# A hybrid encoder layer with 32 experts: the second norm's weights reordered once, the first expert begun on half of its picked rows, the first refill of a weight slot in quarters

## The edit

Three edits. (1) After its first pieces GpSimd copies `g_ffn` once into (k, f) order, by way of an unused part of `catT`, and back; `norm_rows` then reads `g_ffn` in order, while `x_sb` and the output keep their patterns. (2) The matmuls that pick the first rows signal after four of eight pieces (`early_half`); ScalarE copies the low half then, and the first expert waits for `xT_hi` only ahead of its fifth piece. (3) The first refill of slot 0 sends the first half of gate and up as two quarters, the first of them after a quarter of the first expert's gate and up matmuls. The values that slot 0's loads are waited for grow by 16 accordingly.

```diff
--- before.py
+++ after.py
@@ -373,6 +373,7 @@
         f_sq = sem("f_sq")
         f_rstd = sem("f_rstd")
         f_normed = sem("f_normed")
+        g_turned = sem("g_turned")
         f_turned = sem("f_turned")
         f_lo = sem("f_lo")
         f_hi = sem("f_hi")
@@ -392,6 +393,8 @@
         xT_ps = sem("xT_ps")
         xT_lo = sem("xT_lo")
         xT_hi = sem("xT_hi")
+        early_half = sem("early_half")
+        gate_up_quarter = sem("gate_up_quarter")
         gate_up_half = sem("gate_up_half")
         gate_up = sem("gate_up")
         silu_done = sem("silu_done")
@@ -550,10 +553,21 @@
             sp.wait_ge(routed, 1)
             load_up(2, 2, 0)
 
+            def load_quarter(q, e, quarter):
+                here = slice(quarter * HALF // 2, (quarter + 1) * HALF // 2)
+                for (tensor, at), rows, landed in ((gate_at[q], w_gate, gate_in), (up_at[q], w_up, up_in)):
+                    sp.dma_start(tensor[:, at + here.start:at + here.stop], rows[e][:, here]).then_inc(landed[q], 16)
+
             def refill(q, e, done):
 
+                if done == 1:
+                    sp.wait_ge(gate_up_quarter, 1)
+                    load_quarter(q, e, 0)
                 sp.wait_ge(gate_up_half, done)
-                load_in(q, e, 0)
+                if done == 1:
+                    load_quarter(q, e, 1)
+                else:
+                    load_in(q, e, 0)
                 sp.wait_ge(gate_up, done)
                 load_in(q, e, 1)
                 sp.wait_ge(down_done, done)
@@ -636,6 +650,13 @@
 
             for q in range(NT, 2 * NT):
                 silu_piece(0, q)
+            aside = catT[:, 0:2, :].rearrange("p a t -> p (a t)")
+            pool.wait_ge(tables_in, 7 * 16)
+            pool.wait_ge(x_sq, NT)
+            pool.tensor_copy(aside.rearrange("p (k f) -> p k f", k=NK),
+                             g_ffn[:, :].rearrange("p (f k) -> p k f", k=NK)).then_inc(g_turned, 1)
+            pool.wait_ge(g_turned, 1)
+            pool.tensor_copy(g_ffn[:, :], aside).then_inc(g_turned, 1)
 
             def head(h, ahead):
 
@@ -910,11 +931,13 @@
                                              ALU.mult, ALU.add).then_inc(chunk_s, 1)
 
             def norm_rows(j):
+                dve.wait_ge(g_turned, 2)
                 dve.wait_ge(residual, j + 1)
                 dve.wait_ge(f_rstd, 2 * j + 2)
                 by_lane = lambda row: row.rearrange("p (f k) -> p k f", k=NK)
                 dve.scalar_tensor_tensor(x2[:, j, :].rearrange("p (k f) -> p k f", k=NK), by_lane(x_sb[:, j, :]),
-                                         stat[:, 44 + j:45 + j], by_lane(g_ffn[:, :]),
+                                         stat[:, 44 + j:45 + j],
+                                         g_ffn[:, :].rearrange("p (k f) -> p k f", k=NK),
                                          ALU.mult, ALU.mult).then_inc(f_normed, 1)
 
             leave_piece(0, 0)
@@ -1362,7 +1385,10 @@
             act.activation(done_flag[:, 2:3], cols[:, 0:1], ACT.Silu)
 
             def leave_xT(t):
-                act.wait_ge(xT_ps, t + 1)
+                if isinstance(t, int) and t == 0:
+                    act.wait_ge(early_half, 1)
+                else:
+                    act.wait_ge(xT_ps, t + 1)
                 act.activation(xT[:, 0:NK // 2, :].rearrange("p k s -> p (k s)"), ps[:, 0, :], ACT.Copy).then_inc(xT_lo, 1)
 
             def expert(t, p, first, further=False, last=False):
@@ -1385,6 +1411,7 @@
                 act.activation(ysb[p][0:CAP, 0:F], ps[0:CAP, 6 + p, :], ACT.Copy).then_inc(y_lo, 1)
 
             leave_xT(0)
+            act.wait_ge(xT_ps, 1)
             act.activation(xT[:, NK // 2:, :].rearrange("p k s -> p (k s)"), ps[:, 1, :], ACT.Copy).then_inc(xT_hi, 1)
             act.wait_ge(rows_out, NT * 16)
             for p in range(2):
@@ -1660,6 +1687,8 @@
                     ins = pe.matmul(ps[:, k // 4, k % 4 * P:(k % 4 + 1) * P],
                                     x2[:, j, k * P:(k + 1) * P],
                                     early_place[:, j, :, :].rearrange("p e s -> p (e s)"), start=j == 0, stop=j == NT - 1)
+                if k == NK // 2 - 1:
+                    ins.then_inc(early_half, 1)
             ins.then_inc(xT_ps, 1)
 
             def tables():
@@ -1684,13 +1713,16 @@
 
                 if p == 0:
                     pe.wait_ge(xT_lo, t + 1)
-                    pe.wait_ge(xT_hi, t + 1)
                 pe.wait_ge(*gate_here)
                 pe.wait_ge(*up_here)
                 for k in range(NK):
+                    if p == 0 and k == NK // 2:
+                        pe.wait_ge(xT_hi, t + 1)
                     for n, (tensor, at) in enumerate((gate, up)):
                         ins = pe.matmul(ps[n * CAP:(n + 1) * CAP, 2 + p, :], xT[:, k, p * CAP:(p + 1) * CAP],
                                         tensor[:, at + k * F:at + (k + 1) * F], start=k == 0, stop=k == NK - 1)
+                    if k == NK // 4 - 1 and isinstance(t, int) and t == 0 and p == 0:
+                        ins.then_inc(gate_up_quarter, 1)
                     if k == NK // 2 - 1:
                         ins.then_inc(gate_up_half, 1)
                 ins.then_inc(gate_up, 1)
@@ -1720,6 +1752,8 @@
             def in_slot(q, turn):
 
                 landed = 32 * turn if isinstance(turn, int) and turn < 3 else 16 * turn + 32
+                if q == 0 and not (isinstance(turn, int) and turn < 2):
+                    landed = landed + 16
                 return ((gate_at[q], up_at[q], down_at[q]),
                         ((gate_in[q], landed), (up_in[q], landed), (down_in[q], 16 * turn)))
 
```

## What the kernel has to compute

```python
def rmsnorm(x, g, eps=NORM_EPS):
    xf = x.astype(jnp.float32)
    y = xf * lax.rsqrt(jnp.mean(xf * xf, axis=-1, keepdims=True) + eps)
    return (y * g.astype(jnp.float32)).astype(x.dtype)
...
    h_res = h_res + mix
    h_res = h_res + hier_moe(rmsnorm(h_res, g_ffn[l]), w_gr[l], b_gr[l], w_er[l], b_er[l],
                             w_gate[l], w_up[l], w_down[l])
return rmsnorm(h_res, g_final)

# hier_moe, for every expert of every group, over all tokens:
a = jnp.einsum('nd,edf->nef', xt, w_gate[gi])      # 1024 -> 512
u = jnp.einsum('nd,edf->nef', xt, w_up[gi])        # 1024 -> 512
hid = jax.nn.silu(a) * u * combine[:, gi, :, None] # combine is zero for an expert that was not chosen
y = y + jnp.einsum('nef,efd->nd', hid, w_down[gi]) # 512 -> 1024
```

## Where the time went without the edit

| what | before |
|---|---|
| device time, median of 3 (lowest to highest) | 1024.5 us (1024.0 to 1024.6) |
| the profiled execution: its own time / its span | 1027.5 us / 1025.6 us |
| TensorE matmul busy | 887.8 us (87%) |
| VectorE / ScalarE / GpSimd busy | 466.2 / 235.8 / 216.8 us |
| mean granted TensorE clock | 0.962 |
| reducing 128x1024 with a strided input, VectorE L842 | 1930 ns each |

### Its profile

How to read it: one execution, slowest core, us unless ns; L and a number is a source line. 1 busy time by engine, 2 the same in 40 slices (tenths; PEclk the granted TensorE clock), 3 DMA queues, 4 the chain that set the end, 5 groups by cost and what they waited for, 6 DMA issues and landing times.

```text
span 1025.6 us, 11693 instructions
## 1 busy us (share of the span) xinstructions
PE 887.8 (87%) x3913; PEld 450.7 (44%) x3913; DVE 466.2 (45%) x675; ACT 235.8 (23%) x505; POOL 216.8 (21%) x243
## 2 busy tenths in 40 slices
PE   5998999899988996999968888988888898877783
PEld 3444566457545663576653333333333333332331
DVE  1654698569955996498681111011111111111115
ACT  4124322532253224322211111011111111110112
POOL 1012433234231433163201111110111111011015
PEclk9999999999999998999979999899999999899996
DMA  9922020203020005400889999999999999999975
GB/s 290 360 62 59 3 81 1 82 0 82 0 82 0 0 0 170 164 1 1 335 363 382 426 425 428 424 427 428 425 428 427 427 427 427 426 429 427 428 313 198
DMA packets 69729, 252.72 MB, mean 246 GB/s; under 512 B 14368, under 2 KB 47392, under 8 KB 55872
## 3 DMA queue, kind: packets, MB, share of 16 engines
q1 hardware_dynamic: 64256, 242.17, 58.8%
q0 software_dynamic: 4864, 8.01, 2.1%
q10 hardware_dynamic: 576, 2.10, 0.5%
HBM read 244.26 MB, written 16.78 MB: 255 GB/s over the span
## 4 chain that ended last, share of the span: by engine, by line
PE 57%; DVE 15%; DMA 12%; ACT 6%; issue 6%; SPq 2%; POOL 0%; DVEq 0%; ACTq 0%; POOLq 0%
PE ps L1692 18%; DMA ring<-in_w_up 11%; PE ps L1438 10%; PE ps L1715 9%; PE ps L1447 4%; PE ps L1573 4%; DVE sg L793 4%; PE ps L1531 2%; DVE hid L1139 2%; PE ps L1703 2%; DVE square L813 2%; DVE picked L839 1%; ACT sl L1371 1%; ACT probs L1253 1%; PE ps L1486 1%
## 5 line engine op out<-in xcount | busy, mean ns | idle before, releaser
L1438 PE MATMUL ps<-w_sb,hT 128*128 128x512 f32 x512 | 231.0, 598 | 3.8 <-DMA w_sb<-in_w_in 3.0
L1692 PE MATMUL ps<-ring,xT 128*64 128x512 f32 x704 | 155.2, 593 | 8.9 <-DMA ring<-in_w_up 7.6
L1438 PEld LDWEIGHTS ps<-w_sb,hT 128*128 128x128 f32 x512 | 95.6, 191 | 116.3 <-issue 106.4
L1139 DVE SCALAR_TENSOR_TENSOR hid<-ps,wslot,sl 64x512 f32<-64x512 f32 x33 | 25.0, 756 | 224.8 <-ACT sl L1371 224.7
L704 POOL DMA_INDIRECT pair_rows<-ysb,idx_s x32 | 29.4, 919 | 387.7 <-DVE ysb L1148 387.7
L1692 PEld LDWEIGHTS ps<-ring,xT 128*64 128x64 f32 x704 | 54.6, 137 | 106.6 <-issue 105.2
L660 POOL TENSOR_TENSOR ke<-decay,turned 128x896 f32<-128x896 f32 x32 | 69.4, 2169 | 150.6 <-ACT decay L1275 150.5
L1715 PE MATMUL ps<-ring,hidT 128*64 128x512 f32 x352 | 85.2, 627 | 11.9 <-ACT hidT L1375 11.9
L1148 DVE COPY ysb<-ps 64x512 f32<-64x512 f32 x32 | 22.2, 692 | 157.9 <-PE ps L1715 157.9
L1692 PE MATMUL ps<-extra_gate,xT 128*64 128x512 f32 x176 | 77.4, 592 | 4.0 <-DMA extra_rest<-in_w_up 4.0
L1692 PE MATMUL ps<-extra_rest,xT 128*64 128x512 f32 x176 | 77.5, 593 | 0.0
(11 more groups left out here) (228 smaller groups left out, 1109.8 us busy)
## 6 DMA issues: line engine op xcount, KB each, us to landing
ring<-in_w_down SPq DMA_DIRECT2D x22, 2048.0 KB, 27.5
ring<-in_w_gate SPq DMA_DIRECT2D x18, 2048.0 KB, 26.1
ring<-in_w_up SPq DMA_DIRECT2D x18, 2048.0 KB, 31.0
extra_rest<-in_w_down SPq DMA_DIRECT2D x10, 2048.0 KB, 25.8
w_sb<-in_w_in SPq DMA_DIRECT2D x64, 256.0 KB, 4.6
extra_gate<-in_w_gate SPq DMA_DIRECT2D x8, 2048.0 KB, 24.7
extra_rest<-in_w_up SPq DMA_DIRECT2D x8, 2048.0 KB, 29.3
ring<-in_w_gate SPq DMA_DIRECT2D x8, 1024.0 KB, 9.5
```

The source lines that it names most:

```text
L1139: dve.scalar_tensor_tensor(hid[p][CAP:P, :], ps[CAP:P, 2 + p, :], wslot[CAP:P, p, :], sl[p][CAP:P, :], ALU.mult, ALU.mult).then_inc(hid_do ...
L1438: ins = pe.matmul(ps[:, j % 2, :], hT[:, k, j * P:(j + 1) * P], w_sb[:, (2 * k + n) * 512:(2 * k + n + 1) * 512], start=k == 0, stop=k == ...
L1692: ins = pe.matmul(ps[n * CAP:(n + 1) * CAP, 2 + p, :], xT[:, k, p * CAP:(p + 1) * CAP], tensor[:, at + k * F:at + (k + 1) * F], start=k == ...
```

## Expected

The prediction took the stream of expert weights to bound the kernel from the first expert on. Only the norm counted: 1024.5 - 0.4 = 1024.1 us, range 1022.9 to 1025.2 us, with 0.89 for within 0.2%.

## Measured

The kernel needs nearly the same time, 0.46% more.

| what | before | after |
|---|---|---|
| device time, median (lowest to highest) of 6 | 1024.5 us (1023.8 to 1025.6) | 1028.7 us (1028.2 to 1030.7) |
| ratio, 95% interval | | 1.0046 (1.0036 to 1.0057) |
| the profiled execution: its time / its span | 1027.5 / 1025.6 us | 1030.7 / 1028.8 us |
| GpSimd busy | 216.8 us | 219.9 us |
| mean granted TensorE clock | 0.962 | 0.955 |

The change made the kernel 4 to 5 us slower, or 0.46%.

The account below looks back on a forecast made before the run.

Parts of the forecast that it names:

- The stream of weights sets the end, and its start moves with the order of the experts: From the first expert on: expert weights stream at 426 to 429 GB/s; time moves with when that stream becomes continuous.
- Starting the first expert on half of its rows gives nothing: Ahead of the first expert's matmuls: removes at most 1.22 us, taken back by later waits for weights; counted 0.
- The second norm keeps its time, as one of its operands is still strided: Norm ahead of the last logits: x_sb still strided, norm keeps 1.9 to 2.1 us; gain 0.2 to 0.5, at best 1.1 us.
- The quarters send nothing earlier, so they count as zero: Slot 0's first refill: the order of the experts is the wait that ends last, so quarters send nothing earlier.
- The copies on GpSimd cost a few tenths: Near the start of the first head: the two reordering copies on GpSimd may cost a few tenths of a us.
- the way to the slower side: Smaller transfers and the copies beside VectorE's first head cost 2.3 us over the norm's gain: 1026.8 us; slower, chance 0.04.

## Afterwards

### Why the prediction was wrong

The cause of the measured 0.46% is two costs, with no gain against them. GpSimd's two copies of the norm's weights fell beside VectorE's cast of a 128x2048 table just ahead of the first head; that cast is on the chain of waits and went from 1.63 to 3.08 us. The reordering alone made the kernel 0.19% (0.10 to 0.29%) slower, and with the same copies 40 us earlier, where the cast took 1.63 us again, 0.03% (-0.09 to 0.15%). Sending the first half of the first refill as quarters slowed the stream of weights just as it began again: 286 to 295 GB/s in its first 11 us, for 323 to 340 in the kernels that refill in halves. Alone this cost 0.15% (0.06 to 0.25%). With the copies moved and the halves put back, the rest of the change measured 1.0000 (0.9991 to 1.0009) of before. The parts, timed apart from the change, sum to about 0.35% and the change has 0.46% (0.36 to 0.57%); the intervals meet, so a small third part is neither shown nor excluded.

Step by step:

- **The stream of weights sets the end, and its start moves with the order of the experts: right.** From 560 to 900 us it runs at 426 to 427 GB/s before and after (single slices of before have 424 to 429). The one load that is held back until the order is known is issued right after VectorE's last routing step in both (538.46 after 538.28 us; 539.70 after 539.51 us). A first refill cut by partitions, which ran at 217 GB/s for 8 us, made the kernel 0.59% slower.
- **Starting the first expert on half of its rows gives nothing: right.** The 1.22 us ahead of the first expert went away, and alone the edit measured 1.0001 (0.9989 to 1.0013).
- **The second norm keeps its time, as one of its operands is still strided: right, but the sum had a gain for it all the same.** It took 2079 ns for 2086 ns, where an operation of the same form and size with everything in order takes 1276 ns. The clue was a reduction of a single strided input of that size at 1930 ns. The Trainium skill, SBUF — State Buffer, under "Door 1: The DMA port swizzle", says in a note that a read which goes to a new line of 16 bytes each time pays for it; the steps here are 32 bytes, and the trace agrees. The 0.4 us that the sum took off for it did not come.
- **The quarters send nothing earlier, so they count as zero: the first half is right, the second is where the sum failed.** All four went out in a row from 541.02 us on. But a transfer that isn't issued earlier is not free if it is smaller: this term was 0 in the sum and measured 1.5 us alone (0.6 to 2.5). Most of it can be seen in the stream: the quarters alone moved 295 GB/s in its first 11 us, for 323 to 340 in the kernels with halves. That is 0.3 to 0.5 MB less, and takes 0.7 to 1.2 us at the later rate of 427 GB/s. The Trainium skill, DMA: Bandwidth & Descriptors, under Bandwidth, advises transfers of 1 MiB or more. The halves were 1 MB and the quarters 0.5 MB, and the rates are on the side of that rule. Whether the 4 KB rows or the doubled number of transfers is what is slow was not separated. It is slow only just after the pause: from 4 to 8 us after the order was known the quarters moved 264 GB/s, and 417 in the next 4 us, when most packets were still of 4 KB.
- **The copies on GpSimd cost a few tenths: the other term that was mis-sized.** It measured 1.9 us (1.0 to 3.0). The place could have been priced from the trace of before. There the same cast already ran beside GpSimd's own copies, and of three alike the middle one took 1.60 us for 0.61:

```profile
78.95 0.61 POOL L643 COPY now<-vq 128x512 f32<-128x512 f32 x1
79.01 1.63 DVE L951 CAST sums_sb<-sums_raw 128x2048 fp32r<-128x2048 f32 x1
79.51 1.60 POOL L645 COPY now<-ig 128x512 f32<-128x512 f32 x1
81.05 0.61 POOL L647 COPY now<-sg 128x512 f32<-128x512 f32 x1
```

  The cast begins 0.06 us behind a GpSimd copy in before as well. That copy ends 0.55 us after the cast's start, and the cast takes 1.63 us. In the change the copy in front takes 2.05 us and ends 1.99 us after the cast's start, and the cast takes 3.08 us. Both leave about 1.1 us for the cast itself (an estimate from these rows, as no run has the cast with nothing beside it), and the cast grew by as much as the copy in front did, 1.45 for 1.44 us. So the 1.63 us already held a wait of about half a microsecond. The second copy, issued while the cast runs, takes 1.92 us for the 1.04 us that it takes where nothing runs beside it. The Trainium skill, SBUF — State Buffer, under "Who interferes with whom", says that VectorE's copies and casts can take the pair of ports that it shares with GpSimd, and that the one which issues first holds the pair for its whole instruction. The trace agrees, in kind and in size.

The forecast named both costs together as the way to the slower side, at 2.3 us over the gain, with 1026.8 us and a chance of 0.04. Alone they measured 1.9 and 1.5 us, and the change as a whole took 1028.7 us, more than even that. It had seen both costs and worked out neither, while the trace of before had rows for one of them.

### What to carry to other kernels

A copy on GpSimd that is "free" because that engine idles is free only if VectorE has nothing beside it that is on the path: look for a place where one of the two is idle, and read from the trace what an operation of one costs the other there. Don't cut a transfer to send its first part earlier unless its signal is the wait that ends last; if it isn't, the cut brings nothing and can cost, and where a continuous stream follows, that cost stays to the end. Reordering one operand of the norm bought nothing here while the other kept its stride (2079 ns for 2086): look at every operand before you pay for one.

### What the runs showed of the hardware

- Transfers from HBM to 64 of 128 partitions ran at 217 GB/s with the DMA engines shown as fully busy (1.03), where transfers to 128 partitions have 426. The Trainium skill, SBUF — State Buffer, under "Door 1: The DMA port swizzle", says that partitions 0 to 63 are reached by 8 of 16 ports, at 218 GB/s at most. The run agrees, also with transfers to the lower and the upper 64 partitions queued behind each other.
- After the pause the stream took time to come to its rate, even in halves: 323 to 340 GB/s in the first 11 us for 427 later.
- A copy of 128x1024 floats on GpSimd took 2.04 us with a source step of 32 bytes and 1.04 us in order, with nothing beside it.
- VectorE's cast of 128x2048 floats took 1.63 us in each of the six traces in which a GpSimd copy of 0.61 us had begun 0.06 us ahead of it, and 3.08 us in both in which that copy took 2.05 us.
- TensorE's granted clock over the first 11 us of the stream was 1.00 in some kernels and 0.84 to 0.88 in others, and the first expert's down matmuls took 3.65 us in the former, for 5.02 to 5.35 us where the edit was the early half or the reordering alone. The end did not follow it: with 5.02 us the kernel measured 1.0001 of before. The stream and not TensorE sets the end.
